# Masking attention's diagonal blocks on GpSimd, behind the sigmoid, instead of with mask products on TensorE

## The chip, the cores and the metric

The kernel runs on one core of a Trainium2 chip. The metric is the device time of one execution in microseconds, as a median over runs. A profile is one such execution with the hardware profiler on; its trace gives start and duration of the instructions of each engine.

## What is computed

One layer of a streaming encoder on 4096 tokens of width 1024: an input projection, stick-breaking attention with 8 heads of 64 channels beside a gated recurrence, an output projection, and a mixture of 32 experts. The change concerns the attention alone. Per head, and per block of 128 queries, the reference does

```python
mask = key_pos[None, :] < t_pos[:, None]
z = jnp.einsum('bhqd,bhkd->bhqk', q_blk, k).astype(jnp.float32) * scale
log_nb_raw = jax.nn.log_sigmoid(-z)
log_b = z + log_nb_raw
log_nb = jnp.where(mask, log_nb_raw, 0.0)
excl = lax.cumsum(log_nb, axis=3, reverse=True) - log_nb
a = jnp.where(mask, jnp.exp(log_b + excl), 0.0)
return jnp.einsum('bhqk,bhkd->bhqd', a.astype(v.dtype), v)
```

A key at or after the query has no weight and leaves the running product as it is. In terms of the factor `sigmoid(-z)`, which says how much of the stick stays, such a key has the factor one.

## The kernel before

The program is a sequence of stages: projections and recurrence up to about 1062 us, attention up to about 2385 us, then the output projection, the routing and the experts. Within a stage each engine has its own list of instructions, written out by hand, and engines wait for each other on semaphores.

**Tiling of attention.** Heads are taken in pairs (`hp`, four of them). Queries and keys are cut into 8 groups of 512 (`G` for queries, `c` for keys). A unit is one pair (G, c) with c from G down to 0; the units run from G=7 to G=0, so each G begins with its diagonal unit, c = G, and there are 36 units per head pair, 8 of them diagonal. A unit has four steps `s`, one for each tile of 128 queries, and a step treats both heads. In a diagonal unit step s has only 128(s+1) keys, of which the last 128 are the block that needs a mask: 128 diagonal steps, 256 masked blocks.

**One step, engine by engine.** TensorE computes the scores of both heads into `z` (three products per head, from high and low parts, L961). ScalarE takes the sigmoid of `-z` into `stay` (L1033), as factors that say how much stays. VectorE scans along the keys from the last to the first, with a product of the factors, into `R`: in a diagonal step one scan per head (L1090), otherwise one joined scan over both heads of 1025 columns (L1096) that starts from the result of the unit before; a small copy (L1110) carries that result over. When all four steps of a unit are scanned, TensorE transposes `R` back, tile by tile, into `rt` (L981), ScalarE copies it into `RT` (L1043), and TensorE multiplies by differences of values into `out` (L996). At the end of each G ScalarE writes the result out (L1055).

**The order.** The engines go through pairs of steps, with fixed leads. In iteration i TensorE does the transposes of step 2i+2, the scores of steps 2i+8 and 2i+9, the transposes of step 2i+3, and the value products of steps 2i and 2i+1 (`pe_pair`). ScalarE does copy 2i+2, sigmoid 2i+8, copy 2i+3, sigmoid 2i+9 (`act_pair`). VectorE scans steps 2i+8 and 2i+9 (`dve_pair`). Transposes wait for all scans of their unit and for the copy of the step before, as there is one `rt`; scores wait until the sigmoid two steps back has emptied their `z`; a sigmoid waits until the scan four steps back has freed its `stay`. The first three head pairs run in a loop (with the first 8 steps ahead of it), the last is written out.

**The mask.** In a diagonal unit, behind the scores of both steps of a pair, TensorE adds `-1e30`-like entries to the last 128 columns of each `z`: a product of a bf16 identity with a bf16 mask tile, four per pair (L969). The sigmoid then makes ones of them. Only the mask product signals `z_done`, so the sigmoid of the first step of the pair waits for scores and masks of both. GpSimd does nothing in this stage; it fills the identity and mask tiles once at the start of the program (L117 to L129).

```python
if c == G:
    for t in (step, step + 1):
        width = keys_of(c, G, t % 4)
        for h in range(2):
            nc.tensor.matmul(z[t % 2][:, h * GT + width - P:h * GT + width], k.ident_bf[:], k.mask[:],
                             start=False, stop=True).then_inc(z_done, 1)
```

Of the kernel before, what the change touches and what calls it, by code (L numbers as in the profile page):

```python
# [29 lines left out]
F32R = mybir.dt.float32r  # L30
BF16 = mybir.dt.bfloat16
I32 = mybir.dt.int32
U32 = mybir.dt.uint32
ALU = mybir.AluOpType
# [3 lines left out]
P = 128  # L38
# [3 lines left out]
GT = 512  # L42
NG = S // GT
# [24 lines left out]
MASKED = -1e30  # L68
# [23 lines left out]
def hold(engine, k, semaphore, value):  # L92


    engine.wait_ge(semaphore, value)
    engine.sem_inc(k.passed, 1)
# [7 lines left out]
class Constants:  # L104
# [7 lines left out]
    def fill(self, pool):  # L112

        nc, k = self.nc, self.k
        nc.gpsimd.memset(k.eps[:], EPS)
        nc.gpsimd.memset(k.ident[:], 0.0)
        nc.gpsimd.memset(k.ident_bf[:], 0.0)  # L117
        nc.gpsimd.memset(k.rest[:], 0.0)
        nc.gpsimd.memset(k.ones_bf[:], 1.0)
        nc.gpsimd.memset(k.ones[:], 1.0)  # L120
        nc.gpsimd.memset(k.mask[:], 0.0).then_inc(self.filled, 1)
        pool.wait_ge(self.filled, 1)
        nc.gpsimd.affine_select(out=k.ident[:], in_=k.ident[:], compare_op=ALU.not_equal, fill=1.0, base=0,
                                pattern=[[-1, P]], channel_multiplier=1).then_inc(self.selected, 1)
        nc.gpsimd.affine_select(out=k.ident_bf[:], in_=k.ident_bf[:], compare_op=ALU.not_equal, fill=1.0, base=0,
                                pattern=[[-1, P]], channel_multiplier=1)
        nc.gpsimd.affine_select(out=k.rest[:], in_=k.rest[:], compare_op=ALU.is_gt, fill=-1.0, base=0,
                                pattern=[[1, P]], channel_multiplier=-1)
        nc.gpsimd.affine_select(out=k.mask[:], in_=k.mask[:], compare_op=ALU.is_gt, fill=MASKED, base=0,  # L129
                                pattern=[[-1, P]], channel_multiplier=1).then_inc(self.selected, 1)  # L130
        pool.wait_ge(self.selected, 2)

    def load_gain(self, sp):
# [725 lines left out]
def attention(nc, k, io, next_weights):  # L859
# [3 lines left out]
    K = 4 * U  # L863
    SCORE_LEAD, TURN_LEAD = 8, 2
    scale = HD ** -0.5
    with ExitStack() as ctx:
        sb, ps, sem = alloc(nc, ctx)
# [3 lines left out]
        stay = sb("att_stay", [P, 4, 2, GT + 1])  # L871
# [4 lines left out]
        z = [ps(f"att_z{i}", [P, 2 * GT]) for i in range(2)]  # L876
        rt = ps("att_rt", [P, 2, TT, 2, HD])
        out = [ps(f"att_out{i}", [P, GT]) for i in range(2)]
        chunk_loaded = [sem(f"att_chunk_loaded{g}") for g in range(NG - 1)] + [k.chunk_loaded]
        values_loaded = sem("att_values_loaded")  # L880
        z_done = sem("att_z_done")
        stay_ready = sem("att_stay_ready")
        scanned = sem("att_scanned")
        zeroed, carried = sem("att_zeroed"), sem("att_carried")
# [4 lines left out]
        out_copied = sem("att_out_copied")  # L889
        stored = [sem(f"att_stored{i}") for i in range(2)]  # L890
        LOADS = 5
        block = ctx.enter_context(nc.Block())

        def unit_of(step):
# [44 lines left out]
        def keys_of(c, G, qt):  # L939

            return (qt + 1) * P if c == G else GT
# [5 lines left out]
        def scores(pe, hp, step):  # L947

            G, c, s = unit_of(step)
            if s == 0 and (c == G or G == NG - 1):  # L950
                loads = 16 * (LOADS - 1 if c == NG - 1 else LOADS)
                pe.wait_ge(chunk_loaded[c], (hp + step // K) * loads + loads)
            for t in (step, step + 1):
                qt = t % 4
                width = keys_of(c, G, qt)
                rows = slice(qt * P, (qt + 1) * P)
                pe.wait_ge(stay_ready, hp * K + t + 1)
                for n, (a, b) in enumerate(((q_hi, k_hi), (q_lo, k_hi), (q_hi, k_lo))):
                    for h in range(2):
                        lanes = slice(h * HD, (h + 1) * HD)  # L960
                        last = nc.tensor.matmul(z[t % 2][:, h * GT:h * GT + width], a[G][lanes, rows], b[c][lanes, 0:width],  # L961
                                                start=(n == 0), stop=(n == 2 and c != G))
                        if n == 2 and c != G:
                            last.then_inc(z_done, 1)
            if c == G:
                for t in (step, step + 1):
                    width = keys_of(c, G, t % 4)
                    for h in range(2):
                        nc.tensor.matmul(z[t % 2][:, h * GT + width - P:h * GT + width], k.ident_bf[:], k.mask[:],  # L969
                                         start=False, stop=True).then_inc(z_done, 1)  # L970

        def transposes(pe, hp, step):
            G, c, s = unit_of(step)
# [106 lines left out]
        def scans(dve, hp, step):  # L1080
            G, c, s = unit_of(step)
            n = step // 4
            dve.wait_ge(stay_ready, 2 + hp * K + step + 1)
            width = keys_of(c, G, s)
            for half in range(2):
                dve.wait_ge(rt_done[half], hp * K + 4 * n + 4)
            if c == G:
                for h in range(2):
                    one = stay[:, step % 4, h, 0:width][:, ::-1]
                    nc.vector.tensor_tensor_scan(R[:, n % 3, s, h, 0:width][:, ::-1], one, one,  # L1090
                                                 1.0, ALU.mult, ALU.bypass).then_inc(scanned, 1)
            else:
                joined = lambda tile: tile.rearrange("p h n -> p (h n)")[:, 0:2 * GT + 1][:, ::-1]
                dve.wait_ge(scanned, 8 + hp * 8 * U + 8 * (n - 1) + 2 * s + 2)
                dve.wait_ge(carried, hp * CARRIES + carries_ahead(n - 1) + s // 2 + 1)
                nc.vector.tensor_tensor_scan(joined(R[:, n % 3, s, :, :]), joined(stay[:, step % 4, :, :]),  # L1096
                                             joined(turn[:, s, :, :]), R[:, (n - 1) % 3, s, 1, 0:1],
                                             ALU.mult, ALU.add).then_inc(scanned, 2)
# [5 lines left out]
        def carry(dve, hp, n, half):  # L1104

            if n < 0 or units[n % U][1] == 0:
                return
            two = slice(2 * half, 2 * half + 2)
            dve.wait_ge(scanned, 8 + hp * 8 * U + 8 * n + 4 * half + 4)
            nc.vector.tensor_copy(turn[:, two, 0, GT:GT + 1], R[:, n % 3, two, 0, 0:1]).then_inc(carried, 1)  # L1110

        def dve_pair(dve, hp, i, end):

# [994 lines left out]
def build(nc, io):  # L2108
# [8 lines left out]
    with ExitStack() as ctx:  # L2117
        sb, ps, sem = alloc(nc, ctx)
        k = Names()
# [3 lines left out]
        k.h_gathered = sem("h_gathered")  # L2123
        k.h_scattered = sem("h_scattered")
        k.out_scattered = sem("out_scattered")
        k.ident, k.ident_r, k.ident_bf = sb("ident", [P, P]), sb("ident_r", [P, P], F32R), sb("ident_bf", [P, P], BF16)
        k.rest, k.ones_bf, k.ones = sb("rest", [P, P], BF16), sb("ones_bf", [P, P], BF16), sb("ones", [P, 1])
        k.mask = sb("mask", [P, P], BF16)
        k.g_norm1, k.g_mix = sb("g_norm1", [P, DC]), sb("g_mix", [P, DC])
        k.conv_b, k.conv_w = sb("conv_b", [P, NL]), sb("conv_w", [P, CONV, NL])  # L2130
        k.b_r, k.b_i, k.lam = sb("b_r", [P, NL]), sb("b_i", [P, NL]), sb("lam", [P, NL])
# [9 lines left out]
        with ExitStack() as first:  # L2141
            sb_first, _, sem_first = alloc(nc, first)
# [48 lines left out]
```

## Time and profile before

| what | us |
|---|---|
| median of 3 runs | 4434.32 (4432.51 to 4435.57) |
| profiled execution, its own time | 4431.78 |
| span of its trace | 4430.0 |
| TensorE busy in the span | 4205.9 (95%) |
| VectorE busy | 2883.1 (65%) |
| ScalarE busy | 2533.5 (57%) |
| GpSimd busy | 597.7 (13%) |
| attention stage, in the trace | about 1062 to 2385 |

The profiled execution is one more run, and its own time includes what lies around the span of the trace. Busy time counts an instruction from start to end; records of neighbours on one engine can overlap a little, as they are pipelined. "Idle before" an instruction is put down to the event that ended it.

### The profile page before, as it was taken

The page shows a single profiled execution, that of the slowest core. Times are in us where ns is not written, and L with a number is a line of the kernel's source. Part 1 is how long each engine was busy: PE and PEld are TensorE (multiplying, and loading weights), DVE is VectorE, ACT ScalarE, POOL GpSimd, SP SyncE. Part 2 cuts the span into 40 slices and gives each one's busy share as a digit, 9 for nine tenths or more (in the row PEclk, how much of TensorE's full clock was granted, in tenths as well). Part 3 has the DMA queues.
Part 4 walks back from the last instruction along what each step waited for, and adds up shares of the span by engine and source line. Part 5 has one row for each costly group of instructions (what it writes and reads, how often), then busy time and mean ns, then how long its engine had stood idle before and what let it go on. Part 6 is the DMA issues. An engine that isn't in the chain of part 4 may idle for free. (4 is left out here: it accounts for less than half of the span.)

```text
span 4430.0 us, 84336 instructions
## 1 busy us (share of the span) xinstructions
PE 4205.9 (95%) x28496; PEld 3150.3 (71%) x28497; DVE 2883.1 (65%) x3307; ACT 2533.5 (57%) x3434; POOL 597.7 (13%) x792
## 2 busy tenths in 40 slices
PE   7999989997998998999998999969999999999997
PEld 6888867775555555555555888758888788888886
DVE  3222247778998998998996555566565655555665
ACT  3222225556887887888886333246565655545665
POOL 0000002222000000000000111102332332222332
PEclk9999999998999999999999999979999999999999
DMA  4222231113011011011102443247666654555674
GB/s 153 104 103 103 107 107 57 57 57 112 23 37 59 17 43 59 16 38 58 35 7 83 152 151 140 107 162 248 216 237 219 228 200 161 201 190 194 236 255 142
DMA packets 279567, 539.88 MB, mean 122 GB/s; under 512 B 38321, under 2 KB 103857, under 8 KB 279345
## 3 DMA queue, kind: packets, MB, share of 16 engines
q1 hardware_dynamic: 228512, 410.49, 26.5%
q0 software_dynamic: 46224, 118.03, 7.8%
q10 hardware_dynamic: 4608, 8.39, 0.5%
q8 instruction: 140, 2.29, 0.2%
q14 instruction: 83, 0.67, 0.1%
HBM read 410.97 MB, written 176.16 MB: 133 GB/s over the span
## 5 line engine op out<-in xcount | busy, mean ns | idle before, releaser
L1096 DVE TENSOR_TENSOR_SCAN att_R<-att_stay,att_R,att_turn 128x1025 f32<-128x1025 f32 x448 | 1024.9, 2339 | 40.0 <-ACT att_stay L1033 26.8
L1043 ACT ACTIVATE att_RT<-att_rt 128x1024 f32<-128x1024 f32 (+1 forms) x576 | 550.2, 955 | 234.7 <-PE att_rt L981 199.0
L981 PEld LDWEIGHTS att_rt<-ident,att_R 64*128 64x128 f32 x8448 | 319.8, 139 | 351.1 <-issue 347.4
L1033 ACT ACTIVATE att_stay<-att_z 128x1024 f32<-128x1024 f32 (+2 forms) x576 | 546.8, 950 | 18.6 <-PE att_z L969 14.5
L996 PE MATMUL att_out<-att_RT,att_dv 128*64 128x512 f32 (+3 forms) x2304 | 519.4, 572 | 0.0
L981 PE MATMUL att_rt<-ident,att_R 64*128 64x64 f32 x8448 | 388.0, 228 | 74.2 <-ACT att_RT L1043 50.8
L1524 DVE TENSOR_TENSOR ew_lo<-ew_raw,ew_hi 128x1024 fp32r<-128x1024 f32 x384 | 444.0, 1219 | 21.8 <-ACT ew_hi L1517 13.5
L1517 ACT ACTIVATE ew_hi<-ew_raw 128x1024 fp32r<-128x1024 f32 x384 | 373.7, 1047 | 104.1 <-PE ex_down L1912 97.3
L246 PE MATMUL qkv_out<-u_u_hi,qkv_w_hi 128*128 128x512 f32 x768 | 309.8, 403 | 9.4 <-DVE u_u_lo L237 9.4
L246 PE MATMUL qkv_out<-u_u_hi,qkv_w_lo 128*128 128x512 f32 x768 | 301.6, 393 | 0.0
L246 PE MATMUL qkv_out<-u_u_lo,qkv_w_hi 128*128 128x512 f32 x768 | 300.7, 392 | 0.0
L996 PEld LDWEIGHTS att_out<-att_RT,att_dv 128*64 128x64 f32 x2304 | 140.7, 136 | 172.2 <-issue 146.9
L1956 ACT ACTIVATE ex_h_hi<-ex_h_tr 128x256 fp32r<-128x256 f32 x160 | 52.8, 382 | 349.3 <-PE ex_h_tr L1896 349.3
L438 DVE TENSOR_TENSOR qkv_st_lo<-qkv_out,qkv_st_hi 128x512 fp32r<-128x512 f32 x64 | 44.3, 692 | 290.1 <-ACT qkv_st_hi L402 290.1
L1090 DVE TENSOR_TENSOR_SCAN att_R<-att_stay 128x128 f32<-128x128 f32 (+3 forms) x256 | 193.4, 807 | 59.8 <-ACT att_stay L1033 57.2
L246 PE MATMUL lru_out<-u_u_hi,lru_w_hi 128*128 128x512 f32 x512 | 210.6, 411 | 14.7 <-DVE lru_w_lo L314 8.2
L1356 PE MATMUL mix_out<-mix_w_hi,mix_hi 128*128 128x512 f32 x496 | 202.0, 407 | 0.0
L402 ACT ACTIVATE qkv_st_hi<-qkv_out 128x512 fp32r<-128x512 f32 x64 | 38.3, 598 | 285.5 <-PE qkv_out L246 285.5
L246 PE MATMUL lru_out<-u_u_hi,lru_w_lo 128*128 128x512 f32 x512 | 201.3, 393 | 0.0
L246 PE MATMUL lru_out<-u_u_lo,lru_w_hi 128*128 128x512 f32 x512 | 200.6, 392 | 0.0
L1356 PE MATMUL mix_out<-mix_w_hi,mix_lo 128*128 128x512 f32 x496 | 196.7, 397 | 0.0
L1356 PE MATMUL mix_out<-mix_w_lo,mix_hi 128*128 128x512 f32 x496 | 196.4, 396 | 0.0
(275 smaller groups left out, 8360.8 us busy)
## 6 DMA issues: line engine op xcount, KB each, us to landing
ew_raw<-in_w_e_gate SPq DMA_DIRECT2D x32, 2048.0 KB
ew_raw<-in_w_e_up SPq DMA_DIRECT2D x32, 2048.0 KB
ew_raw<-in_w_e_down SPq DMA_DIRECT2D x32, 2048.0 KB
u_x<-in_x SPq DMA_DIRECT2D x64, 512.0 KB, 5.2
mix_x<-in_x SPq DMA_DIRECT2D x32, 512.0 KB, 5.0
s_h<-mix_h SPq DMA_DIRECT2D x32, 512.0 KB, 3.7
s_u<-mix_u SPq DMA_DIRECT2D x32, 512.0 KB, 4.5
s_q_hi<-qkv_st_hi SPq DMA_DIRECT2D x32, 256.0 KB, 2.0
```

The lines of the kernel that those rows point to most:

```text
L246: last = nc.tensor.matmul(bank[:], w[:, c, col:col + P], u[:, c, :], start=(c == 0 and n == 0), stop=(c == DC - 1 and n == 2))
L438: nc.vector.tensor_tensor(st_lo[m % 4][:], out[m % 4][:], f32(st_hi[m % 4][:]), ALU.subtract).then_inc(qk_low, 1)
L981: last = nc.tensor.transpose(rt[:, half, qt, h, :], R[lanes, n % 3, qt, h, s * P:(s + 1) * P], k.ident[lanes, lanes])
L996: last = nc.tensor.matmul(sums, dv[:, c * TT + s, h * HD:(h + 1) * HD], RT[:, s, first:, h, :, :].rearrange("p t half q -> p t (half q)"), ...
L1033: done = nc.scalar.activation(stay[:, step % 4, :, 0:width], z_pair[:, :, 0:width], ACT.Sigmoid, scale=-scale)
L1043: nc.scalar.activation(RT[:, s, first:, :, :, :].rearrange("p t h half q -> p (t h) half q"), turned_pair, ACT.Copy).then_inc(rt_copied, 1)
L1090: nc.vector.tensor_tensor_scan(R[:, n % 3, s, h, 0:width][:, ::-1], one, one, 1.0, ALU.mult, ALU.bypass).then_inc(scanned, 1)
L1096: nc.vector.tensor_tensor_scan(joined(R[:, n % 3, s, :, :]), joined(stay[:, step % 4, :, :]), joined(turn[:, s, :, :]), R[:, (n - 1) % 3, ...
L1356: end = nc.tensor.matmul(half_out[half][n][:], a[:, t, c, :], w[:, c, n * GT:(n + 1) * GT], start=(c == half * NP and m == 0), stop=(c == ...
L1517: self.nc.scalar.activation(self.hi[:, m, cols], self.raw[:, m, cols], ACT.Copy).then_inc(self.high_ready[m], 1)
L1524: engine.tensor_tensor(self.lo[:, m, cols], self.raw[:, m, cols], f32(self.hi[:, m, cols]), ALU.subtract).then_inc(self.low_ready[m], 1)
L1956: nc.scalar.activation(h_hi[:, 2 * half:2 * half + 2, :], h_tr[half].rearrange("p (f n) -> p f n", f=2), ACT.Copy).then_inc(h_hi_ready[hal ...
```

## The change

The mask products go, with the tiles `ident_bf` and `mask`. The last of the three score products of each head now signals `z_done` in every unit. GpSimd gets a list for the attention stage: for each diagonal step it waits for the sigmoid, then one select over both heads writes ones into the block of 128 columns of `stay` where the key is not before the query, and signals `masked`. VectorE's diagonal scans wait for `masked` instead of the sigmoid.

```diff
@@ class Constants, fill
-        nc.gpsimd.memset(k.ident_bf[:], 0.0)
...
-        nc.gpsimd.memset(k.ones[:], 1.0)
-        nc.gpsimd.memset(k.mask[:], 0.0).then_inc(self.filled, 1)
+        nc.gpsimd.memset(k.ones[:], 1.0).then_inc(self.filled, 1)
...
-        nc.gpsimd.affine_select(out=k.ident_bf[:], in_=k.ident_bf[:], compare_op=ALU.not_equal, fill=1.0, base=0,
-                                pattern=[[-1, P]], channel_multiplier=1)
...
-        nc.gpsimd.affine_select(out=k.mask[:], in_=k.mask[:], compare_op=ALU.is_gt, fill=MASKED, base=0,
-                                pattern=[[-1, P]], channel_multiplier=1).then_inc(self.selected, 1)
@@ attention, scores
-                                                start=(n == 0), stop=(n == 2 and c != G))
-                        if n == 2 and c != G:
+                                                start=(n == 0), stop=(n == 2))
+                        if n == 2:
                             last.then_inc(z_done, 1)
-            if c == G:
-                for t in (step, step + 1):
-                    width = keys_of(c, G, t % 4)
-                    for h in range(2):
-                        nc.tensor.matmul(z[t % 2][:, h * GT + width - P:h * GT + width], k.ident_bf[:], k.mask[:],
-                                         start=False, stop=True).then_inc(z_done, 1)
@@ attention, scans
-            dve.wait_ge(stay_ready, 2 + hp * K + step + 1)
+            if c == G:
+                dve.wait_ge(masked, hp * MASKS + 4 * (NG - 1 - G) + s + 1 + (step // K) * MASKS)
+            else:
+                dve.wait_ge(stay_ready, 2 + hp * K + step + 1)
@@ attention, GpSimd's list
+        def mask_diagonal(pool, hp, step):
+            G, c, s = unit_of(step)
+            if c != G:
+                return
+            width = keys_of(c, G, s)
+            hold(pool, k, stay_ready, 2 + hp * K + step + 1)
+            block = stay[:, step % 4, :, width - P:width]
+            nc.gpsimd.affine_select(out=block, in_=block, compare_op=ALU.is_gt, fill=1.0, base=0,
+                                    pattern=[[0, 2], [-1, P]], channel_multiplier=1).then_inc(masked, 1)
+
+        def pool_pair(pool, hp, i, end):
+
+            for step in (2 * i, 2 * i + 1):
+                if step + SCORE_LEAD < end:
+                    mask_diagonal(pool, hp, step + SCORE_LEAD)
```

TensorE's list before, at the second pair of steps of a diagonal unit, in the loop over head pairs: the scores of steps 2 (384 keys) and 3 (512 keys), the masks, the transposes of the step that is next, and the value products (`att_q_hi` and the like are high and low parts of queries and keys).

```order
L961 MATMUL att_z<-att_k_hi,att_q_hi 128x384 x2
L961 MATMUL att_z<-att_k_hi,att_q_lo 128x384 x2
L961 MATMUL att_z<-att_k_lo,att_q_hi 128x384 x2
L957 REGISTER_ALU
L961 MATMUL att_z<-att_k_hi,att_q_hi 128x512 x2
L961 MATMUL att_z<-att_k_hi,att_q_lo 128x512 x2
L961 MATMUL att_z<-att_k_lo,att_q_hi 128x512 x2
L969 MATMUL att_z<-mask,ident_bf 128x128 x4
L981 MATMUL att_rt<-ident,att_R 128x64 x16
L996 MATMUL att_out<-att_RT,att_dv 64x512 x4
```

The same place in the changed kernel:

```order
L957 MATMUL att_z<-att_k_hi,att_q_hi 128x384 x2
L957 MATMUL att_z<-att_k_hi,att_q_lo 128x384 x2
L957 MATMUL att_z<-att_k_lo,att_q_hi 128x384 x2
L953 REGISTER_ALU
L957 MATMUL att_z<-att_k_hi,att_q_hi 128x512 x2
L957 MATMUL att_z<-att_k_hi,att_q_lo 128x512 x2
L957 MATMUL att_z<-att_k_lo,att_q_hi 128x512 x2
L971 MATMUL att_rt<-ident,att_R 128x64 x16
L986 MATMUL att_out<-att_RT,att_dv 64x512 x4
```

The four mask products between the scores and the transposes are gone; nothing else on TensorE has moved (line numbers shift, as the file is shorter above).

GpSimd's list, before, from the end of the recurrence to the stage barrier, has no instruction of the attention stage. In the changed kernel there stand four selects for the first diagonal unit ahead of the loop, and 32 in the loop, whose first ones are shown:

```order
L528 UNCONDITIONAL_BRANCH
L83 ISA x3
L1121 UNCONDITIONAL_BRANCH
L1112 AFFINE_SELECT att_stay<-att_stay 128x2x128 x4
L1007 UNCONDITIONAL_BRANCH
L1007 ISA
L1112 AFFINE_SELECT att_stay<-att_stay 128x2x128
L95 REGISTER_ALU
L1112 AFFINE_SELECT att_stay<-att_stay 128x2x128
```

Behind the loop stand the last 28. With the loop run three times that is 4 + 96 + 28 = 128 selects of 128 partitions by 2 heads by 128 columns, where there were none.

## Rows read from the trace of the kernel before

**Rows 1.** Busy time by engine in the attention stage (start:end, us, five engines, clock, DMA).

```profile
1062.00:2385.00 1323.00, 1248.73 (x14406) 754.37 (x14404) 1220.89 (x930) 1065.87 (x1269) 0.00 (x0) 0.99 0.13 41
```

**Rows 2.** Groups by line and shape in that stage (busy us, mean ns | idle before).

```profile
L1090 DVE TENSOR_TENSOR_SCAN att_R<-att_stay 128x384 f32<-128x384 f32 x64 | 57.8, 945 | 55.0 <-ACT att_stay L1033 55.0
...
L969 PE MATMUL att_z<-mask,ident_bf 128*128 128x128 bf16 x256 | 25.6, 223 | 0.0
```

**Rows 3.** VectorE in order of time, one diagonal unit (start, us, instruction, [idle before]).

```profile
1247.66 6.84 DVE L1096 TENSOR_TENSOR_SCAN att_R<-att_stay,att_R,att_turn 128x1025 f32<-128x1025 f32 x3
1254.42 1.88 DVE L1090 TENSOR_TENSOR_SCAN att_R<-att_stay 128x128 f32<-128x128 f32 x4
1257.89 1.81 DVE L1090 TENSOR_TENSOR_SCAN att_R<-att_stay 128x384 f32<-128x384 f32 x2 [1.59 <-ACT att_stay L1033]
...
1259.85 2.34 DVE L1090 TENSOR_TENSOR_SCAN att_R<-att_stay 128x512 f32<-128x512 f32 x2
1262.76 2.35 DVE L1096 TENSOR_TENSOR_SCAN att_R<-att_stay,att_R,att_turn 128x1025 f32<-128x1025 f32 x1 [0.57 <-ACT att_stay L1033]
...
1272.53 2.35 DVE L1096 TENSOR_TENSOR_SCAN att_R<-att_stay,att_R,att_turn 128x1025 f32<-128x1025 f32 x1 [0.55 <-ACT att_stay L1033]
```

**Rows 4.** ScalarE in order of time, the same unit.

```profile
1251.08 1.02 ACT L1043 ACTIVATE att_RT<-att_rt 128x1024 f32<-128x1024 f32 x1 [0.60 <-PE att_rt L981]
1252.00 0.38 ACT L1033 ACTIVATE att_stay<-att_z 128x256 f32<-128x256 f32 x1
...
1255.60 1.03 ACT L1043 ACTIVATE att_RT<-att_rt 128x1024 f32<-128x1024 f32 x1 [1.03 <-PE att_rt L981]
1257.04 0.81 ACT L1033 ACTIVATE att_stay<-att_z 128x768 f32<-128x768 f32 x1 [0.41 <-PE att_z L969]
...
1258.80 1.02 ACT L1033 ACTIVATE att_stay<-att_z 128x1024 f32<-128x1024 f32 x1
...
1261.31 1.02 ACT L1033 ACTIVATE att_stay<-att_z 128x1024 f32<-128x1024 f32 x1
```

**Rows 5.** TensorE in order of time, the same unit.

```profile
1252.25 0.72 PE L981 MATMUL att_rt<-ident,att_R 64*128 64x64 f32 x16 [0.22 <-ACT att_RT L1043]
...
1255.91 0.41 PE L961 MATMUL att_z<-att_k_hi,att_q_hi 64*128 64x512 f32 x2
...
1256.72 0.40 PE L969 MATMUL att_z<-mask,ident_bf 128*128 128x128 bf16 x4
1257.05 0.71 PE L981 MATMUL att_rt<-ident,att_R 64*128 64x64 f32 x16
...
1264.06 0.71 PE L981 MATMUL att_rt<-ident,att_R 64*128 64x64 f32 x16
```

**Rows 6.** VectorE in order of time, a diagonal unit of the last head pair.

```profile
2300.16 2.34 DVE L1090 TENSOR_TENSOR_SCAN att_R<-att_stay 128x512 f32<-128x512 f32 x2
2302.74 2.35 DVE L1096 TENSOR_TENSOR_SCAN att_R<-att_stay,att_R,att_turn 128x1025 f32<-128x1025 f32 x1 [0.23 <-issue]
...
2312.13 2.35 DVE L1096 TENSOR_TENSOR_SCAN att_R<-att_stay,att_R,att_turn 128x1025 f32<-128x1025 f32 x1 [0.17 <-ACT att_stay L1033]
```

**Rows 7.** Groups of GpSimd at the program's start: a select over 128 columns.

```profile
L123 POOL TENSOR_SCALAR_AFFINE_SELECT ident<-ident 128x128 f32<-128x128 f32 x1 | 0.3, 285 | 0.3 <-POOL mask L121 0.3
```

**Rows 8.** ScalarE and GpSimd in order of time, recurrence: how soon GpSimd follows.

```profile
742.17 0.73 ACT L701 ACTIVATE lru_a<-lru_r,lru_slope 128x512 f32<-128x512 f32 x1
...
743.14 1.07 POOL L841 TENSOR_TENSOR lru_sq<-lru_a 128x512 f32<-128x512 f32 x1 [38.95 <-ACT lru_a L701]
```

**Rows 9.** Recurrence: scans and GpSimd products by line (min/median/max ns), then in time.

```profile
L758 DVE TENSOR_TENSOR_SCAN lru_h<-lru_a,lru_state,lru_sq x32: 1253/1260/2266, 708.8 to 1051.9; 128x512 f32<-128x512 f32 x32
...
L845 POOL TENSOR_TENSOR lru_sq<-lru_th,lru_ig x32: 1270/1632/2187, 697.8 to 1048.7; 128x512 f32<-128x512 f32 x32
...
1045.40 7.72 DVE L758 TENSOR_TENSOR_SCAN lru_h<-lru_a,lru_state,lru_sq 128x512 f32<-128x512 f32 x4 [1.31 <-POOL lru_sq L845]
```

**Rows 10.** TensorE in order of time at the program's start.

```profile
15.62 1.94 PE L220 MATMUL u_tr<-ident,u_x 128*128 128x128 f32 x8 [15.62 <-DVE u_x L210]
```

More of the change, by code:

```diff
@@ L124, in fill @@
                                 pattern=[[-1, P]], channel_multiplier=1).then_inc(self.selected, 1)
-        nc.gpsimd.affine_select(out=k.ident_bf[:], in_=k.ident_bf[:], compare_op=ALU.not_equal, fill=1.0, base=0,
-                                pattern=[[-1, P]], channel_multiplier=1)
         nc.gpsimd.affine_select(out=k.rest[:], in_=k.rest[:], compare_op=ALU.is_gt, fill=-1.0, base=0,
-                                pattern=[[1, P]], channel_multiplier=-1)
-        nc.gpsimd.affine_select(out=k.mask[:], in_=k.mask[:], compare_op=ALU.is_gt, fill=MASKED, base=0,
-                                pattern=[[-1, P]], channel_multiplier=1).then_inc(self.selected, 1)
+                                pattern=[[1, P]], channel_multiplier=-1).then_inc(self.selected, 1)
         pool.wait_ge(self.selected, 2)
@@ L881, in attention @@
         z_done = sem("att_z_done")
+        masked = sem("att_masked")
         stay_ready = sem("att_stay_ready")
@@ L891, in attention @@
         LOADS = 5
+        MASKS = 4 * NG
         block = ctx.enter_context(nc.Block())
@@ L1110, in carry, with _ @@
             nc.vector.tensor_copy(turn[:, two, 0, GT:GT + 1], R[:, n % 3, two, 0, 0:1]).then_inc(carried, 1)
+        def mask_diagonal(pool, hp, step):
[11 more added lines that the diff above has]
+                    mask_diagonal(pool, hp, step + SCORE_LEAD)
+        @block.gpsimd
+        def _(pool):
+            over_heads(pool, pool_pair)
         def dve_pair(dve, hp, i, end):
@@ L2125, in build @@
         k.out_scattered = sem("out_scattered")
-        k.ident, k.ident_r, k.ident_bf = sb("ident", [P, P]), sb("ident_r", [P, P], F32R), sb("ident_bf", [P, P], BF16)
+        k.ident, k.ident_r = sb("ident", [P, P]), sb("ident_r", [P, P], F32R)
         k.rest, k.ones_bf, k.ones = sb("rest", [P, P], BF16), sb("ones_bf", [P, P], BF16), sb("ones", [P, 1])
-        k.mask = sb("mask", [P, P], BF16)
         k.g_norm1, k.g_mix = sb("g_norm1", [P, DC]), sb("g_mix", [P, DC])
```

## Prediction

> **What bounds the kernel now.** The change touches only the attention stage, so I first read the busy time of each engine in that stretch [rows 1]: from 1062 to 2385 us TensorE is busy 1248.73 of 1323.00 us, VectorE 1220.89, ScalarE 1065.87, GpSimd nothing, and TensorE's granted clock is 0.99, which is its upper level, 2.4 GHz. Two engines near full say that neither alone sets the pace; the reader has to see which one waits, and where.
>
> The groups of instructions of the stage [rows 2] show the two things that meet here. The 256 mask products are 25.6 us of TensorE's busy time. VectorE sits idle 55.0 us before the scans of width 384, which are step 2 of each diagonal unit, and there it waits for the sigmoid.
>
> The third view is one diagonal unit in time order on three engines [rows 3 to 5]; it is unit G=4 of the first head pair, at 1254 us. I call its steps 0 to 3 and those of the next units 4 to 7, 8 and so on. Ahead of it VectorE runs back to back (three joined scans from 1247.66, with no idle time noted) and is about 2 us behind ScalarE: the sigmoid of step 0 ends at 1252.00 + 0.38 = 1252.38, its scans start at 1254.42. The diagonal scans are short, so VectorE catches up and waits three times: 1.59 us before step 2, 0.57 before step 4, 0.55 before step 8 [rows 3]. In these waits the unit's length is set by the path transposes, ScalarE's copy, transposes, sigmoid. A microsecond taken from that path is gained; one added to VectorE's own path costs nothing while it fits into the waits. I read the scans of the whole stage in this way: six diagonal units in each head pair (G=6 to 1) have the waits before steps 2 and 4, and of the 32 diagonal units eight stand differently: the first, the last, and two at each of the three joints of head pairs, where G=0 is followed at once by G=7.
>
> **The mask products leave TensorE.** A unit has two groups of four, one in each pair of steps. The first group is worth nothing: the transposes behind it start at 1252.25 after 0.22 us of idle time, released by ScalarE's copy of 1251.08, which ends at 1252.10 [rows 4, 5]. Without the group they wait 0.15 us behind the same copy. The second group starts at 1256.72, and the transposes behind it at 1257.05. The copy that they need too runs from 1255.60 for 1.03 us, to 1256.63; with the same 0.15 us they can start at 1256.78. So the path gains 1257.05 - 1256.78 = **0.27 us** a unit, and not the whole of a group.
>
> Also the sigmoid of step 2 no longer waits for the products of step 3. Those begin at 1255.91 [rows 5], so the scores of step 2 are finished about then. The sigmoid stood at 1257.04 [rows 4]; it now follows the copy of 1255.60 by the 0.92 us that the first pair shows (1251.08 to 1252.00), at 1256.52, and ends 0.81 us later at 1257.33. The sigmoids of steps 3 and 4 move with the transposes, by 0.27 us: from 1258.80 to 1258.53 and from 1261.31 to 1261.04, ending 1.02 us later.
>
> **The selects enter between sigmoid and scan.** There are 128, each over 256 columns. The trace has one over 128 columns in 0.285 us [rows 7]: the bounds are 0.29 (no growth with width) and 0.57 us (twice); I take 0.50, nearer to the double since the work is by element. From ScalarE's end to GpSimd's start the trace shows 743.14 - (742.17 + 0.73) = 0.24 us [rows 8], and I add 0.03 us (an estimate, the smallest step that these records show) to VectorE's start.
>
> GpSimd and VectorE also get in each other's way. A scan in the stage ahead takes 1.26 us as a rule and up to 2.27 us when it runs beside a GpSimd product, and that product goes from 1.27 to 2.19 us [rows 9]. Each loses about one operation of the other. So I let a select that is asked for during a scan begin when the scan ends. The Trainium skill, "SBUF — State Buffer", section "Who interferes with whom", says that a VectorE instruction with two SBUF inputs and a GpSimd instruction that reads SBUF take turns, and that the second one blocks for the whole of the first. By this the sum is the one below; with free overlap it would be about 1 us lower. The trace agrees with it as far as rows 9 go.
>
> Now the unit once more, by these prices. Step 0: its select is held until the joined scan ends at about 1254.50, so step 0 starts some 0.6 us late; step 1 gets another select. At most 1.1 us are lost by then, and the 1.59 us of idle time before step 2 hide them. Step 2: 1257.33 + 0.24 + 0.50 + 0.03 = 1258.10, against 1257.89 now; its two scans take 1.81 us, to 1259.91. Step 3: the sigmoid ends at 1259.55, GpSimd could start at 1259.79, waits for the scan until 1259.91, writes until 1260.41; scan at 1260.44 instead of 1259.85, and 2.34 us long, to 1262.78. Step 4 has no select. Its sigmoid ends at 1262.06, and VectorE followed it by 0.43 us (1262.33 to 1262.76), so 1262.49; VectorE is free at 1262.78 and starts then, 0.02 us later than now. Step 8: VectorE now needs 1271.98 - 1262.76 = 9.22 us from step 4 until it is ready for step 8, so 1272.00; the path through TensorE gives 1272.53 - 0.27 = 1272.26. The later one counts: the unit is **0.27 us shorter**. The transposes of this unit need all four scans; they start at 1264.06 - 0.27 = 1263.79 [rows 5], a microsecond after 1262.78, so nothing is passed on to TensorE.
>
> In the last head pair, which is written outside the loop, the waits are smaller: 0.23 us before step 4 and 0.17 before step 8 [rows 6]. There step 3, late by 0.59 us, ends at 2300.16 + 0.59 + 2.34 = 2303.09, step 4 starts 0.35 us late, and 0.17 of it go into the next wait: 0.18 us longer.
>
> Sum: 18 units x -0.27 = -4.9 us; 6 units x +0.18 = +1.1 us; the other eight between -0.27 and +0.59 each, for which I take 0. Together **-3.8 us**. GpSimd waits with nothing behind it but its next select, and nobody else waits for it in this stage. What is dropped at the start of the program is worth 0: TensorE's first product waits until 15.62 us for VectorE [rows 10]. The profiled execution took 4431.78 us, 2.5 us under the median of 4434.32, and it goes to 4428.0; the median goes to 4430.5. A measurement of this kernel can tell about 0.2%, 8.9 us, from no change.
>
> **The rivals.** A: TensorE bounds after all, and every mask product counts. For it: 1248.73 of 1323.00 us busy, VectorE's waits in every unit. Against it: the 0.22 us of idle time behind the first group. It gives the whole 25.6 us of [rows 2]: 4408.7 us.
>
> B, slower: the select beside the scans takes longer than the waits can hide. With a select of x us, step 2 starts at 1257.60 + x, step 3 at 1259.44 + 2x, and VectorE is ready for step 8 at 1271.00 + 2x; from x = 0.77 us on that is later than 1272.53. The product of rows 9 grew by 2.19 / 1.27 = 1.72; 0.57 x 1.72 = 0.98 us would then cost 0.43 us in each of 18 units (8 us), 0.18 + 0.96 = 1.14 us in each of 6 (7 us), and where the joints hide little, two selects of 0.98 + 0.27 us in each of eight (20 us): 35 us at most, some 20 if the joints hide most. That is 4454 us. For it: rows 9. Against it: a select reads one tensor and not two, and within a unit it meets few scans, as VectorE waits for it.
>
> C: the select is starved, as VectorE's queue runs back to back, and all 128 are exposed in full at 0.50 + 0.27 us: +98 us, less the waits of [rows 2], 55.0 us: 4478 us. Against it: VectorE itself stops at each mask, which leaves the gap.
>
> **How the numbers follow.** Forecast 0.58, A 0.18, B 0.18, C 0.06. The forecast's own range, from the bounds of the select (0.29 to 0.57 us) and of the eight units (-2 to +5 us), is 4426 to 4437. The range to hold 8 in 10 takes in most of A and B: 4412 to 4455. Faster by over 0.2%, below 4425.4: 0.19, nearly all of it A. Slower, above 4443.2: 0.23, B and C with an edge off. Within: 0.58.
>
> **What would show it.** In the changed profile: no mask products; 128 selects of 0.4 to 0.6 us on GpSimd; VectorE's idle time before the width 384 now ended by GpSimd, and that before step 4 nearly gone in the first three head pairs; the transposes behind the second pair's scores a quarter of a microsecond after ScalarE's copy rather than behind a product; the stage 2 to 6 us shorter. Wrong it is if selects run over 0.77 us, if transposes begin to wait for scans, or if the period from unit to unit shrinks by more than 0.3 us.

## The result and the profile after

| what | before | after |
|---|---|---|
| median of 20 runs each, us | 4434.35 (4428.98 to 4438.60) | 4427.50 (4423.57 to 4433.89) |
| profiled execution, us | 4431.78 | 4429.59 |
| first to last diagonal scan in its trace, us | 1314.87 | 1309.00 |

The medians are 6.9 us apart. The ratio is 0.9987, with an interval of 0.9981 to 0.9993, which is 5.8 us less, with 3.1 to 8.4 us in the interval. Twenty runs of each set the gain apart from zero, but it is less than the 0.2% that the prediction called no change. The median is 3.0 us under its 4430.5.

The busy time of the engines in the attention stage, as in [rows 1]:

```profile
1062.00:2385.00 1323.00, 1234.77 (x14176) 741.41 (x14176) 1225.97 (x930) 1065.42 (x1274) 95.90 (x128) 0.99 0.13 41
```

25.6 us of mask products are gone, and TensorE is busy 14.0 us less. GpSimd's 128 selects are new, and VectorE is busy 5.1 us more. By groups, as in [rows 2]:

```profile
L1112 POOL TENSOR_SCALAR_AFFINE_SELECT att_stay<-att_stay 128x256 f32<-128x256 f32 x128 | 95.9, 750 | 1227.8 <-ACT att_stay L1023 1227.1
L1083 DVE TENSOR_TENSOR_SCAN att_R<-att_stay 128x512 f32<-128x512 f32 x64 | 75.4, 1220 | 8.8 <-POOL att_stay L1112 8.8
L1083 DVE TENSOR_TENSOR_SCAN att_R<-att_stay 128x384 f32<-128x384 f32 x64 | 57.8, 944 | 42.7 <-POOL att_stay L1112 42.7
...
L1083 DVE TENSOR_TENSOR_SCAN att_R<-att_stay 128x128 f32<-128x128 f32 x64 | 26.1, 448 | 11.1 <-POOL att_stay L1112 11.1
```

The wait before the scans of width 384 is still there, 42.7 instead of 55.0 us, and GpSimd now ends it. The mean of a select, 750 ns, misleads. The view of that line alone has the spread (shortest, median, longest in ns):

```profile
L1112 POOL TENSOR_SCALAR_AFFINE_SELECT att_stay<-att_stay x128: 405/411/2337, 1062.2 to 2373.7; 128x256 f32<-128x256 f32 x128
```

The median is 411 ns and the longest 2337; 24 of 128 take over 1 us. Now the unit of [rows 3 to 5], with GpSimd first:

```profile
1252.04 1.97 POOL L1112 TENSOR_SCALAR_AFFINE_SELECT att_stay<-att_stay 128x256 f32<-128x256 f32 x1 [46.85 <-ACT att_stay L1023]
1254.22 0.61 POOL L1112 TENSOR_SCALAR_AFFINE_SELECT att_stay<-att_stay 128x256 f32<-128x256 f32 x1 [0.21 <-ACT att_stay L1023]
1256.97 0.41 POOL L1112 TENSOR_SCALAR_AFFINE_SELECT att_stay<-att_stay 128x256 f32<-128x256 f32 x1 [2.14 <-ACT att_stay L1023]
1259.15 0.41 POOL L1112 TENSOR_SCALAR_AFFINE_SELECT att_stay<-att_stay 128x256 f32<-128x256 f32 x1 [1.77 <-ACT att_stay L1023]
```

```profile
1246.96 6.84 DVE L1089 TENSOR_TENSOR_SCAN att_R<-att_stay,att_R,att_turn 128x1025 f32<-128x1025 f32 x3
1254.20 2.07 DVE L1083 TENSOR_TENSOR_SCAN att_R<-att_stay 128x128 f32<-128x128 f32 x4 [0.40 <-POOL att_stay L1112]
1257.41 1.81 DVE L1083 TENSOR_TENSOR_SCAN att_R<-att_stay 128x384 f32<-128x384 f32 x2 [1.15 <-POOL att_stay L1112]
...
1259.60 2.34 DVE L1083 TENSOR_TENSOR_SCAN att_R<-att_stay 128x512 f32<-128x512 f32 x2 [0.32 <-POOL att_stay L1112]
1261.90 2.35 DVE L1089 TENSOR_TENSOR_SCAN att_R<-att_stay,att_R,att_turn 128x1025 f32<-128x1025 f32 x1
...
1271.74 2.35 DVE L1089 TENSOR_TENSOR_SCAN att_R<-att_stay,att_R,att_turn 128x1025 f32<-128x1025 f32 x1 [0.61 <-ACT att_stay L1023]
```

The select of step 0 begins 0.22 us after its sigmoid, in the middle of the last joined scan. That scan ends at 1246.96 + 6.84 = 1253.80, and the select 0.21 us later. Its own 0.41 us of work became 1.97, and VectorE starts another 0.19 us behind it, at 1254.20. The next one stands beside the scans of step 0 and takes 0.61. The selects of steps 2 and 3 have VectorE to themselves (that of step 3 but for 0.07 us) and take 0.41, and VectorE starts 0.03 us behind them. Step 2 starts at 1257.41, which is 1256.75 (end of its sigmoid) + 0.22 + 0.41 + 0.03. The wait before step 4 is gone.

TensorE and ScalarE at the same place:

```profile
1255.02 1.03 ACT L1033 ACTIVATE att_RT<-att_rt 128x1024 f32<-128x1024 f32 x1 [1.02 <-PE att_rt L971]
1255.94 0.81 ACT L1023 ACTIVATE att_stay<-att_z 128x768 f32<-128x768 f32 x1
```

```profile
1251.68 0.71 PE L971 MATMUL att_rt<-ident,att_R 64*128 64x64 f32 x16 [0.54 <-ACT att_RT L1033]
...
1255.79 0.40 PE L957 MATMUL att_z<-att_k_lo,att_q_hi 64*128 64x512 f32 x2
1256.19 0.71 PE L971 MATMUL att_rt<-ident,att_R 64*128 64x64 f32 x16
```

The transposes of the first pair wait 0.54 us for the same copy, where they waited 0.22 us [rows 5]: the first group was worth nothing. Those of the second pair start 0.14 us behind ScalarE's copy (end 1256.05), and right behind the scores. The sigmoid of step 2 no longer waits for TensorE. It started at 1257.04 [rows 4], so it is 1.10 us earlier; 0.58 of that are gains of the units ahead, the rest, 0.52, is its own.

The last head pair, the unit of [rows 6]:

```profile
2292.60 1.81 DVE L1083 TENSOR_TENSOR_SCAN att_R<-att_stay 128x384 f32<-128x384 f32 x2 [1.18 <-POOL att_stay L1112]
...
2294.78 2.34 DVE L1083 TENSOR_TENSOR_SCAN att_R<-att_stay 128x512 f32<-128x512 f32 x2 [0.32 <-POOL att_stay L1112]
2297.04 2.33 DVE L1089 TENSOR_TENSOR_SCAN att_R<-att_stay,att_R,att_turn 128x1025 f32<-128x1025 f32 x1
```

From step 3 to step 4 it was 2302.74 - 2300.16 = 2.58 us; now it is 2297.04 - 2294.78 = 2.26. So 0.32 us of delay fit in there, not only the 0.23 that the row showed as idle, as scans without a wait overlap a little in the records.

### The profile page after: what moved, and what is told of

It reads as the page before. It is cut to its first block and busy times, and to the rows that moved or that the text cites. A ratio compares the mean times of both kernels' runs of the same rounds, so it can differ in the third digit from the quotient of the medians.

```text
span 4427.8 us, 84328 instructions
## 1 busy us (share of the span) xinstructions
PE 4192.7 (95%) x28239; PEld 3138.1 (71%) x28241; DVE 2889.2 (65%) x3307; ACT 2530.4 (57%) x3434; POOL 695.7 (16%) x916
## 5 line engine op out<-in xcount | busy, mean ns | idle before, releaser
L1089 DVE TENSOR_TENSOR_SCAN att_R<-att_stay,att_R,att_turn 128x1025 f32<-128x1025 f32 x448 | 1024.2, 2337 | 23.4 <-ACT att_stay L1023 12.8
L1112 POOL TENSOR_SCALAR_AFFINE_SELECT att_stay<-att_stay 128x256 f32<-128x256 f32 x128 | 95.9, 750 | 1227.8 <-ACT att_stay L1023 1227.1
```

## The experiments

Each step's place in the trace of a version was set beside the same step before. **Stage** is the time from the first to the last diagonal scan, in one profiled execution. A **joint** is where one head pair follows another; at two of the three the loop **turns**, from its end to its start. Totals have an interval where several runs were made.

### No masks at all

The changed kernel without the selects; VectorE waits for the sigmoid again. This leaves out the masking, so keys at or after the query in the diagonal blocks count. Later stages route tokens by these values, so the total (4390.41 us) says nothing here; the stage has the same work.

```diff
-            if c == G:
-                dve.wait_ge(masked, hp * MASKS + 4 * (NG - 1 - G) + s + 1 + (step // K) * MASKS)
-            else:
-                dve.wait_ge(stay_ready, 2 + hp * K + step + 1)
+            dve.wait_ge(stay_ready, 2 + hp * K + step + 1)
...
-        @block.gpsimd
-        def _(pool):
-            over_heads(pool, pool_pair)
```

> The changed kernel without its selects: diagonal blocks aren't masked at all, VectorE's diagonal scans wait for the sigmoid again. Measure: from the first to the last diagonal scan that starts (step 0 of the first unit, step 3 of the last), 1314.87 us before and 1309.00 us with the change. Theory (the path transposes, copy, transposes, sigmoid sets the unit; the selects lie in VectorE's waits): 1308 to 1310 us, the same as with the change, and VectorE's wait before step 2 grows by about the 0.66 us that select and signalling take. Rival (the selects hold something up that the path has to wait for): 3 us or more below 1309.

Stage 1307.13 us, against 1309.00 with the selects: a little under the range expected, and short of the rival's 3 us. The units G=6 to 1 of the last head pair get 0.25 to 0.29 us shorter, but for 0.11 at G=6, as with the selects, and those of the loop show the same steps as the changed kernel. So the selects cost next to nothing, and no cheaper way to write the ones would bring more than the 1.9 to 3.1 us between this stage and the two executions of the change (1309.00, 1310.23). VectorE's wait before step 2 didn't grow by 0.66 us a unit as expected: it is 40.9 us in all, against 42.7. Without the selects step 2 starts some 0.63 us sooner, but the scans of steps 0 and 1 are done sooner by as much.

### Products and selects

The kernel before, with the selects and VectorE's wait for them added.

```diff
+            if c == G:
+                dve.wait_ge(masked, hp * MASKS + 4 * (NG - 1 - G) + s + 1 + (step // K) * MASKS)
+            else:
+                dve.wait_ge(stay_ready, 2 + hp * K + step + 1)
...
+            nc.gpsimd.affine_select(out=block, in_=block, compare_op=ALU.is_gt, fill=1.0, base=0,
+                                    pattern=[[0, 2], [-1, P]], channel_multiplier=1).then_inc(masked, 1)
```

> The kernel before with the selects added: the mask products stay on TensorE, GpSimd writes the same ones again, VectorE waits for GpSimd. Same measure (1314.87 us before). Theory: selects are hidden in the first three head pairs; in the last, whose waits are smaller, up to 0.2 us a unit show: 1315 to 1317 us in all, so no change in the total. Rival (selects are exposed, 0.66 us each): 1340 us and more, and the change's gain would be a larger gain on TensorE minus this cost.

4433.58 us, ratio 0.9996 (0.9987 to 1.0005). The diagonal units G=6 to 1 of the first three head pairs keep their length (within 0.06 us, but for one that is 0.08 shorter), those of the last get some 0.1 us longer. The stage is 1318.33 us, over the range expected. The excess stands at the joints of head pairs: the first comes 1.6 us later, where TensorE's clock falls, and then TensorE waits longer at the loop's turns (8.68 and 8.25 us, against 7.13 and 7.30). Both vary from execution to execution, as the two repeats below show, though no repeat had waits as long as these. This execution took 4436.11 us, the longest of eleven.

### Selects for the second pair only, and for the first pair only

Steps 2 and 3 get selects and steps 0 and 1 keep their products; and the other way round.

```diff
+            by_product = c == G and s < 2
...
-                                                start=(n == 0), stop=(n == 2 and c != G))
-                        if n == 2 and c != G:
+                                                start=(n == 0), stop=(n == 2 and not by_product))
+                        if n == 2 and not by_product:
                             last.then_inc(z_done, 1)
-            if c == G:
+            if by_product:
```

(The second version has `s >= 2` there.)

> Selects for steps 2 and 3 of each diagonal unit alone; steps 0 and 1 keep their mask products on TensorE. Same measure (1314.87 before, 1309.00 with the change). Theory (only the second group stood on the path): the whole gain, 1307 to 1310 us, 0.27 to 0.30 us from unit to unit as with the change. In the changed kernel's trace TensorE's granted clock falls to 0.5 at 1379 and at 2376 us behind waits in which a first group used to stand; if the missing products are the reason, the clock stays at 1.0 there in this run. Rival A (each product counts by its TensorE time): half of the gain, about 1312 us.

> The other half: selects for steps 0 and 1 alone; steps 2 and 3 keep their mask products on TensorE. Same measure (1314.87 before, 1309.00 with the change). Theory: no gain from unit to unit, 1314 to 1316 us. Rival A: half of the gain, about 1312 us.

Second pair only: 4426.97 us, ratio 0.9984 (0.9975 to 0.9993), stage 1307.50. First pair only: 4435.06 us, ratio 1.0003 (0.9994 to 1.0012), stage 1315.92. With the first, the units G=6 to 1 get 0.2 to 0.4 us shorter, 0.27 on the mean, in all four head pairs; with the second most move by less than 0.02. The selects stand apart as well, second pair first:

```profile
L1125 POOL TENSOR_SCALAR_AFFINE_SELECT att_stay<-att_stay 128x256 f32<-128x256 f32 x64 | 27.1, 424 | 1295.0 <-ACT att_stay L1036 1295.0
```

```profile
L1125 POOL TENSOR_SCALAR_AFFINE_SELECT att_stay<-att_stay 128x256 f32<-128x256 f32 x64 | 69.7, 1090 | 1256.1 <-ACT att_stay L1036 1254.9
```

The whole gain comes from taking the second group of products away, and the long selects are those of the first pair, where they are hidden. Half of the change has the whole of its effect, and in the loop more: measured at ScalarE's copies, its 18 units G=6 to 1 gained 4.7 us with the second pair only, 3.3 with the whole change and 3.2 with no masks at all. So to take the first group away as well costs some 1.4 us there, and not by the selects (the totals can't tell the two versions apart).

The clock at 1379 us stayed at 1.00 with the second pair only, as the expectation asked if missing products are the reason; at 2376 us it fell again. They are not the reason: it also fell at 1380 us in the version with all products and all selects.

### Two selects for each mask

A select into a tile that nobody reads, then the real one, which waits for it.

```diff
+            hold(pool, k, doubled, hp * MASKS + 4 * (NG - 1 - G) + s + 1 + (step // K) * MASKS)
+            nc.gpsimd.affine_select(out=twice[:], in_=block, compare_op=ALU.is_gt, fill=1.0, base=0,
+                                    pattern=[[0, 2], [-1, P]], channel_multiplier=1).then_inc(doubled, 1)
             nc.gpsimd.affine_select(out=block, in_=block, compare_op=ALU.is_gt, fill=1.0, base=0,
```

> The changed kernel with every select done twice: first into a spare tile, then in place; so GpSimd needs about 0.9 us instead of 0.41 before VectorE may scan. Measure: from the first to the last diagonal scan that starts, 1309.00 us with the change. Theory (rival B's threshold: from about 0.77 us a select the waits no longer hide it, and step 3, delayed twice, pushes step 4 and then step 8): some 0.4 us more per diagonal unit in the first three head pairs, about 1.2 in the last, 0 to 1 for the eight at the joints and ends: 1318 to 1333 us, the total 10 to 24 us over the changed kernel. Rival (the waits have room for it still): 1308 to 1311 us.

4431.96 us, ratio to before 0.9996 (0.9987 to 1.0005); stage 1314.48, under the range expected. The two selects of step 2 of a unit:

```profile
2251.47 0.41 POOL L1114 TENSOR_SCALAR_AFFINE_SELECT att_twice<-att_stay 128x256 f32<-128x256 f32 x1 [1.75 <-ACT att_stay L1024]
2251.84 0.41 POOL L1116 TENSOR_SCALAR_AFFINE_SELECT att_stay<-att_stay 128x256 f32<-128x256 f32 x1
```

Together they take 0.78 us. In the loop the scans of step 3 come some 0.7 us later than in the changed kernel, and ScalarE's copies of the same unit don't move: VectorE waits less behind the unit, which gets 0.03 us longer on the mean. In the last head pair the units G=6 to 1 get 0.57 to 0.80 us longer, most of them 0.67 to 0.69. So the expectation was too high for the loop: the waits there hide selects of 0.78 us together, and only the last pair pays.

### Ones without reading

A fill of the whole block in place of the select. It leaves out all weights in the diagonal blocks; again the total (4411.34 us) says nothing.

```diff
-            nc.gpsimd.affine_select(out=block, in_=block, compare_op=ALU.is_gt, fill=1.0, base=0,
-                                    pattern=[[0, 2], [-1, P]], channel_multiplier=1).then_inc(masked, 1)
+            nc.gpsimd.memset(block, 1.0).then_inc(masked, 1)
```

> The select replaced by a fill of the whole block of 128 columns with ones, which writes SBUF but reads nothing; the blocks below the diagonal are lost with it. In the changed kernel 24 of 128 selects last over 1 us (to 2.34), each beside a joined scan, against 0.41 alone. Theory (it is the select's reading that has to wait for the scan's second input): none over 0.6 us, and step 0 of a unit no longer starts late. Rival (writing waits as well, or GpSimd's start is what is late): still some 20 over 1 us. Stage 1307 to 1310 us either way, as the late step 0 lies in a wait.

Its line alone (shortest, median, longest in ns), and the fill of step 0 beside VectorE's scans:

```profile
L1112 POOL MEMSET att_stay<- x128: 312/313/318, 1062.4 to 2373.6; 128x256 f32 x128
```

```profile
1252.35 0.31 POOL L1112 MEMSET att_stay<- 128x256 f32 x1 [46.97 <-ACT att_stay L1023]
```

```profile
1247.33 6.84 DVE L1089 TENSOR_TENSOR_SCAN att_R<-att_stay,att_R,att_turn 128x1025 f32<-128x1025 f32 x3
1254.09 2.07 DVE L1083 TENSOR_TENSOR_SCAN att_R<-att_stay 128x128 f32<-128x128 f32 x4
```

No fill is held, though 1252.35 lies in the middle of a joined scan, and step 0 needs no wait. The stage, 1308.55 us, is that of the change: the holding cost nothing.

### A copy ahead of each select

Is it the reading that holds a GpSimd instruction, or the kind of the select? The kernel with two selects, with a plain copy as the first.

```diff
-            nc.gpsimd.affine_select(out=twice[:], in_=block, compare_op=ALU.is_gt, fill=1.0, base=0,
-                                    pattern=[[0, 2], [-1, P]], channel_multiplier=1).then_inc(doubled, 1)
+            nc.gpsimd.tensor_copy(twice[:], block).then_inc(doubled, 1)
```

> The changed kernel, with a plain GpSimd copy of the block (2 x 128 columns, into a tile that nobody reads) ahead of each select; the select waits for the copy. The write-only version had none of its 128 instructions over 0.32 us, the selects have 24 over 1 us. Theory 'an instruction of GpSimd that reads SBUF is held until the running scan ends': the copies take the selects' place at step 0, 20 to 35 of the 128 copies take over 1 us and end about 0.2 us after the scan's end, and the selects behind them are mostly at 0.41 us. Rival 'it is the select's own kind that is held, not the reading': no copy takes over 0.6 us, and the selects behind them are held as before. Stage (first to last diagonal scan): 1311 to 1318 us by the first, as with the doubled select (1314.48).

```profile
L1114 POOL COPY att_twice<-att_stay x128: 391/505/2547, 1064.9 to 2381.0; 128x256 f32<-128x256 f32 x128
```

28 copies take over 1 us, all at step 0, and each of them ends 0.19 us after the scan it stands beside. The selects behind them are short (median 0.41, three over 1 us). A copy is held like a select, a fill is not: it is the reading. The stage is 1314.16 us, inside the range expected.

### The mask products of each step behind its own scores

The kernel before, with two groups of two products instead of one of four, so that the sigmoid of step 2 need not wait for the scores of step 3.

```diff
-            if c == G:
-                for t in (step, step + 1):
-                    width = keys_of(c, G, t % 4)
+                if c == G:
                     for h in range(2):
```

(The line is inside the loop over the two steps now.)

> The kernel before with the mask products of each step right behind that step's own scores, nothing on GpSimd. So the sigmoid of step 2 no longer waits for the scores of step 3, but TensorE does as much as before. Same measure (1314.87 before). Theory (the gain is TensorE's time ahead of the second transposes, not the sigmoid's earlier start): the sigmoid of step 2 comes about 0.4 us sooner, VectorE's wait before step 2 shrinks, and the unit stays as long: 1314 to 1317 us, no change in the total. Rival (the early sigmoid is what shortens the unit): 0.2 us or more gained per unit, 1309 us or less.

4445.68 us, ratio 1.0026 (1.0016 to 1.0036): slower, against the expectation. The same number of products takes TensorE longer:

```profile
1256.88 0.41 PE L961 MATMUL att_z<-att_k_hi,att_q_hi 64*128 64x384 f32 x1
...
1257.62 0.28 PE L967 MATMUL att_z<-mask,ident_bf 128*128 128x128 bf16 x2
...
1258.73 0.28 PE L967 MATMUL att_z<-mask,ident_bf 128*128 128x128 bf16 x2
1258.95 0.70 PE L979 MATMUL att_rt<-ident,att_R 64*128 64x64 f32 x16
```

The first scores of step 2 in the kernel before, and in the changed one:

```profile
1255.29 0.44 PE L961 MATMUL att_z<-att_k_hi,att_q_hi 64*128 64x384 f32 x2
```

```profile
1254.71 0.42 PE L957 MATMUL att_z<-att_k_hi,att_q_hi 64*128 64x384 f32 x2
```

From there to the transposes it is 1258.95 - 1256.88 = 2.07 us here, 1257.05 - 1255.29 = 1.76 in the kernel before [rows 5], and 1256.19 - 1254.71 = 1.48 in the changed one. Four products in one place cost 0.28 us of that stretch, the same four in two places 0.59. The sigmoid of step 2 does come some 0.5 us earlier, but it is the transposes behind the pair that set the unit's end: the 24 units G=6 to 1 are 0.2 to 0.5 us longer each, 8.0 of the 10.3 us by which the stage grew (1325.14).

### The change and the kernel before once more

> The changed kernel once more, to see what changes from one execution to the next. Theory: the gain of 0.27 to 0.30 us at each diagonal unit stands to 0.02 us, while TensorE's waits at the two turns of the loop over head pairs (6.1 us each in the first profile, 7.1 and 7.3 before) and the falls of the clock near 1379 and 2376 us come out otherwise, by a microsecond or more each. Rival (these two belong to the change): the same waits to 0.2 us and the same falls.

> The kernel before once more, unchanged: does the stage vary from execution to execution as that of the changed kernel did (1309.00 and 1310.23 us from first to last diagonal scan)? Theory 'the turns of the loop and the falls of the clock vary by themselves, by 1 to 2 us': 1313 to 1317 us here against 1314.87, with the wait at the first turn of the loop other than 7.13 us or another set of low-clock stretches; the diagonal units of the first head pair all keep their place to each other within 0.05 us. Rival 'they are fixed by the program': 1314.87 within 0.3 us, with the same waits at the turns.

One more execution of each gave stages of 1310.23 (4428.37 us in all) and 1313.22 us (4437.32 in all). From unit to unit within a head pair, the steps keep their places within 0.1 us in both, but for the first units of a head pair and, after the change, one unit near the end of the last (some 0.2 us). What differs most are the joints. TensorE's wait at the first turn of the loop was 7.13 us and then 6.77 before, and 2.69 + 3.38 and then 4.29 after the change. The clock differs as well. In the stretch 1375 to 1390 us its mean (the third figure from the end of the row) was 0.89 in the first execution of the change:

```profile
1375.00:1390.00 15.00, 12.13 (x140) 7.06 (x138) 10.11 (x10) 9.51 (x16) 2.65 (x5) 0.89 0.33 104
```

and 1.00, the upper level of 2.4 GHz, in the repeat:

```profile
1375.00:1390.00 15.00, 12.15 (x150) 7.14 (x148) 11.71 (x13) 10.73 (x18) 2.82 (x6) 1.00 0.36 108
```

In four of the twelve traces the clock is at 0.5 for 3.4 us from 1379, 1380 or 1381 us on (the change, products and selects, first pair only, two selects). In these four ScalarE's copies come 1.1 to 1.6 us later there than in the kernel before; the other versions show no such jump. Versions with products and without are on both sides. The rival "fixed by the program" falls. A difference of 1 to 2 us between two profiled stages is nothing.

## Why the prediction came out as it did

**The bound: right.** The pace of a unit is set by transposes, copy, sigmoid, not by the sum of TensorE's work. Rival A (all 25.6 us) and rival C fell with the result. Rival B's long selects do occur, up to 2.34 us and far over its 0.98, but only in the first pair of steps, whose delay the wait before step 2 takes. Within the second pair they are short, as the prediction argued against B. The doubled select shows B's cost where it has a place, in the last head pair.

**First group 0, second group 0.27 us: right for each alone.** The two halves of the change gave 0.00 and 0.27 us a unit on the mean. Taken away together, they gave less.

**18 loop units x -0.27 = -4.9 us: the unit was right, the sum too large.** The units G=3, 2, 1 of the second head pair moved ScalarE's copies by -0.28, -0.29, -0.28 us. But over the six units G=6 to 1 the three loop pairs gained 1.12, 1.10 and 1.10 us, 3.3 in all (3.1 in the repeat). With the first groups kept it was 4.7, so the term that failed here is the 0 of the first group. Some 0.15 us is lost again ahead of the units G=5, 4 and 3, where TensorE now has waits that end with nothing the profile shows, about 0.15 us ahead of G=3 and 0.20 to 0.24 ahead of the other two (under 0.07 at all these places in the kernel before):

```profile
1190.82 0.71 PE L971 MATMUL att_rt<-ident,att_R 64*128 64x64 f32 x16 [0.21 <-issue]
```

Those of 0.20 to 0.24 us stand at the same six places (about 1191, 1245, 1524, 1578, 1857, 1911 us) in each of the six traces without any mask product in the attention stage, and in none of the six that kept at least one group. What they wait for stays open.

**6 units of the last pair x +0.18 = +1.1 us: wrong, and of the wrong sign.** They got shorter by 0.25 us on the mean (1.50 us in all, 1.16 in the repeat). Two sizes were off. The select takes 0.41 us, not 0.50, and hardly had to wait for the scan of step 2; so step 3 came 0.33 us late rather than 0.59. And the waits before steps 4 and 8 hid 0.1 us more each than the idle times of [rows 6] say, since scans without a wait overlap in the records. 0.26 + 0.1 + 0.1 is about the 0.45 between +0.18 and -0.27: a unit there ends in the same path as in the loop.

**The other eight units at 0:** with the loop's turns they gave -1.05 us in the profiled pair of executions and -0.36 against the repeat of the change. That is inside their range, and inside what the joints vary by themselves.

So -3.8 us was forecast for the stage, and -5.87 and -4.64 were seen against the first execution of before, -4.22 and -2.99 against the second: the forecast lies between them. That it came so near is in part luck: the loop gave 1.6 us less than its term and the last pair 2.6 us more, and these two errors mostly cancelled. The medians say -6.9 us, with 3.1 in the interval. Whether more than the stage's part is real stays open: the rest of the program varies by as much. From ScalarE's last copy to the end of the span, where the change has no instruction, two of the versions with the reference's masks took 2035.82 (two selects) and 2042.31 us (mask per step).

**The lock between GpSimd and VectorE: right, but of no consequence.** The prediction let a select begin when the scan ends. The runs show that an instruction which reads ends 0.19 to 0.21 us after the scan's end, and not the select's whole time after it, with its start recorded long before, so that the profile calls it busy. The Trainium skill, "SBUF — State Buffer", section "Who interferes with whom", says that a VectorE instruction with two SBUF inputs contends with a GpSimd instruction that reads SBUF, and not with one that only writes it. The traces agree: 24 selects and 28 copies over 1 us, no fill over 0.318.

**What would show it:** the mask products are gone, and the wait before step 4 is gone too. The transposes come 0.14 us behind the copy, and the stage is 3 to 6 us shorter. "Selects of 0.4 to 0.6 us" holds for 96 of 128, eight lie between 0.6 and 1 us, 24 above; the prediction had said itself that step 0's is held, and should have said what that looks like. By its letter a sign of being wrong came true, selects over 0.77 us; but these 24 are all at step 0, where the wait before step 2 hides them.

## What to carry to other kernels

Work taken from a busy engine is worth what the next release on the path moves, not its busy time: 25.6 us of products bought some 4 us, and half of them, taken away alone, bought nothing. When a new instruction enters a chain, look for the wait that it fills, place by place: the same select, doubled, cost 0.03 us a unit in the loop and some 0.7 in the last head pair. And small idle times in the records understate the room: compare start with start, as neighbours overlap by a tenth of a microsecond.

## What the runs showed of the hardware

- A GpSimd instruction that reads SBUF beside a running scan of VectorE lasts until 0.2 us after the scan's end and is recorded as busy all along (up to 2.55 us for 0.39 us of copying); one that only writes runs through in 0.31 us.
- Mask products cost by the place more than by the piece: four in one group lengthen TensorE's stretch by 0.28 us, two groups of two by 0.59 us.
- Two executions of one kernel had another set of low-clock stretches and other waits at the loop's turns, 1.2 to 1.7 us of the stage, while most units between them kept their length within 0.1 us. A stretch of 3.4 us at half the clock near 1380 us went with a delay of 1.1 to 1.6 us.
